# A PEER layer on one core: 384 instead of 448 tokens computed densely, their outputs summed over all experts in PSUM, 192 instead of 128 tokens gathered

### What does this kernel compute?

```
q = (xb @ w_pq).reshape(PEER_BLOCK, PEER_HEADS, 2, D_KEY // 2)
s = jnp.einsum('thpd,hpnd->thpn', q, sub_keys)
s_top, i_top = lax.top_k(s, PEER_TOPK)
...
f_s, f_pos = lax.top_k(cand, PEER_TOPK)
e_idx = jnp.take_along_axis(cidx, f_pos, axis=-1)
g = jax.nn.softmax(f_s, axis=-1)
act = jax.nn.gelu(jnp.einsum('thkd,td->thk', peer_u[e_idx], xb))
return jnp.einsum('thk,thkd->td', g * act, peer_v[e_idx])
```

### Which lines change?

ND goes from 448 to 384 (three full tiles, NG = 6 pieces of gates). The gathered tokens are now `FULL` (the last 128, 128 slots each) and `HALF` (64 tokens, 384 to 447). The HALF tokens stand twice on the partitions: rows 0 to 63 take their slots 0 to 63, rows 64 to 127 their slots 64 to 127, so they need 64 gathers for each of peer_u and peer_v. A step has 12 slots, two of FULL and one of HALF in turn, and six landing buffers. Two small DMAs move half of HALF's choices to the other partitions.

In the outputs the roles are swapped: the gated activations (128 tokens) are stationary, peer_v is the moving operand, 512 columns wide, and the result stands by token rows in six PSUM banks (0 to 5), which accumulate over all 128 expert blocks and are read once, after the loop. The activations use banks 6 and 7. The 8 evictions of a step are gone; the scale by gate2 is done once at the end on VectorE, from rows that PE and ScalarE build early (`gate_rows`). peer_v comes in its natural layout, one block a DMA, into four buffers; the gates of a step come in one DMA of 1024-byte runs in place of two of 512-byte runs. PE takes activations and outputs in turn by block.

```diff
-ND = T - P
-PTILES = [(t * P, min(P, ND - t * P)) for t in range((ND + P - 1) // P)] + [(ND, P)]
+PTILES = [(0, P), (P, P), (2 * P, P), (3 * P, CHUNK), (T - P, P)]
+NDT = 3
+ND = NDT * P
+HALF, FULL = NDT, NDT + 1
+LAST_ORDER = (FULL, 0, 1, 2, HALF)
-PER = 2 * SLOTS // NGR
+PER = 12
-EARLY_AT = (7, 7, 1, 4, 1, 5, 1, 1, 5)
+EARLY_AT = (6, 6, 1, 5, 1, 5, 1, 7)
 CHOOSE_AFTER = {1: 2, 3: 3, NG - 1: NPT - 1}
-GB = 4
+GB = 6
...
+            def outputs(g, e, edge=None):
+
+                pe.wait_ge(s["galo"], g(GROUP, e + 1))
+                pe.wait_ge(s["vlo"], g(GROUP, e + 1))
+                begin, end = edge == "first" and e == 0, edge == "tail" and e == 3
+                for t in range(NDT):
+                    c = slice(t * P, (t + 1) * P)
+                    for h in range(2):
+                        d = slice(h * 512, (h + 1) * 512)
+                        out = ps[:, 2 * t + h, :]
+                        mm(out, ga_hi[:, e, c], v_hi[:, e % 2, d], begin, False)
+                        mm(out, ga_hi[:, e, c], v_lo[:, e % 2, d], False, False)
+                        ins = mm(out, ga_lo[:, e, c], v_hi[:, e % 2, d], False, end)
+                ins.then_inc(s["fmm"], 1)
...
             def pe_step(g, par, half, edge=None):
+                before = g.plus(-1)
                 if edge != "tail":
...
+                    activations(g, par, 0)
+                if edge != "first":
+                    outputs(before, 2, edge)
+                if edge != "tail":
+                    activations(g, par, 1)
+                if edge != "first":
+                    outputs(before, 3, edge)
+                if edge != "tail":
+                    activations(g, par, 2)
+                    outputs(g, 0, edge)
+                    outputs(g, 1, edge)
...
             def slot_op(g, par, half, u):
 
                 dve.wait_ge(s_g[u % GB], g(PER // GB * 16, u // GB * 16 + 16))
+                h2_rows, f_rows = (h2_half, f_half) if u % 3 == 2 else (h2_full, f_full)
...
             def dve_step(g, par, half, edge=None):
...
+                u_low(g, par, 1)
...
+                slots(0, 1)
+                weighted(g, par, 0)
+                slots(2, 3)
+                u_low(g, par, 2)
+                weighted_low(g, 0)
+                v_low(g, 0)
+                slots(4)
+                weighted(g, par, 1)
+                slots(5, 6)
+                weighted_low(g, 1)
+                v_low(g, 1)
+                slots(7, 8)
+                weighted(g, par, 2)
+                weighted(g, par, 3)
+                if edge != "last":
+                    u_low(after, 1 - par, 0)
+                slots(9)
+                weighted_low(g, 2)
+                weighted_low(g, 3)
+                v_low(g, 2)
+                slots(10, 11)
...
             def gathering_h2():
...
+                t0 = PTILES[HALF][0]
+                f(h2_half[:].rearrange("p (k c t) -> p k c t", c=2, t=HB),
+                  h2T[:, :, t0:t0 + HB].unsqueeze(2).to_broadcast([P, KD, 2, HB])).then_inc(s["h2te"], 1)
+                for i, to in enumerate((h2_full, h2_half)):
+                    act.wait_ge(s["h2t"], i + 1)
+                    f(to[:], ps[:, 4 + 2 * i:6 + 2 * i, :].rearrange("p b n -> p (b n)")).then_inc(s["h2te"], 1)
```

More of the change, by code:

```diff
@@ L102 @@
 WIDTH = dict(ada=KD, ada2=KD, ada3=KD, ada4=KD, w_in=KD, w_in2=KD, w_uq=QK, w_o=KD, w_pq=KD)
+SH1, SC1, GT1, SH2, SC2, GT2 = (KD * i for i in range(6))
 def wait(eng, sem, value):
@@ L298, in build @@
+        gb2 = at("gb2", [P, 2, D], B)
         ident = consts[:, C_ID:C_ID + P]
@@ L898, in pe_step, with activations @@
+            def activations(g, par, j):
+                w = (par + j) % 2
+                pe.wait_ge(s["ulo"], g(EARLY, j + 1))
+                wait(pe, s["ag"], g(EARLY, j - 1))
+                for k in range(KD):
+                    c = slice(k * P, (k + 1) * P)
+                    ins = three(ps[:, 6 + w, 0:ND], (w_hi[:, w, c], w_lo[:, w, c]),
+                                (act_hi[:, k, 0:ND], act_lo[:, k, 0:ND]), k, KD)
+                ins.then_inc(s["amm"], 1)
             def pe_step(g, par, half, edge=None):
+                before = g.plus(-1)
@@ L1266, in conditioning @@
                 ins.then_inc(s["mod"], 1)
-            SH1, SC1, GT1, SH2, SC2, GT2 = (KD * i for i in range(6))
             conditioning(0, 2 * KD, ps[:, 0, 0:4 * KD])
@@ L1622, in dve_step @@
                 before, after = g.plus(-1), g.plus(1)
-                for j in range(EARLY if edge != "tail" else 1):
-                    if edge != "tail":
-                        if j < EARLY - 1:
-                            u_low(g, par, j + 1)
-                        elif edge != "last":
-                            u_low(after, 1 - par, 0)
-                    if j > 0:
-                        weighted(g, par, j - 1)
-                        weighted_low(g, par, j - 1)
-                    elif edge != "first":
-                        weighted(before, 1 - par, EARLY - 1)
-                        weighted(before, 1 - par, EARLY)
-                        v_low(before, 3)
-                        weighted_low(before, 1 - par, EARLY - 1)
-                        weighted_low(before, 1 - par, EARLY)
-                    if j == 1 and edge not in ("last", "tail"):
-                        indices(0 if edge == "turn" else g(1, 1) if half == 0 else g(1, 1 - NGR // 2), 1 - par)
-                    if edge != "tail" and j > 0:
-                        slot_op(g, par, half, j - 1)
@@ L1643, in dve_step, with slots @@
-                for d in range(KD):
-                    if edge != "first":
-                        dve.wait_ge(s["fmm"], g(KD, d + 1 - KD))
-                        wait(dve, s["fe"], g(KD, d + 1 - 2 * KD))
-                        v.scalar_tensor_tensor(x0T[:, d, 0:ND], ps[:, 2 + d % 4, 0:ND], mod[:, GT2 + d, 0:1],
-                                               x0T[:, d, 0:ND], ALU.mult, ALU.add).then_inc(s["fe"], 1)
-                    if edge != "tail" and d % 2 == 0 and d >= 2:
-                        v_low(g, d // 2 - 1)
-                    if edge != "tail" and d in (0, 1, 3, 4, 5, 7):
-                        slot_op(g, par, half, 2 + (0, 1, 3, 4, 5, 7).index(d))
+                def slots(*us):
+                    for u in us:
+                        slot_op(g, par, half, u)
@@ L1654, in dve_step @@
+                if edge != "first":
+                    v_low(before, 3)
                 if edge == "tail":
                     return
+                u_low(g, par, 1)
+                if edge != "last":
+                    indices(0 if edge == "turn" else g(1, 1) if half == 0 else g(1, 1 - NGR // 2), 1 - par)
+                slots(0, 1)
[4 more added lines that the diff above has]
+                v_low(g, 0)
```

456 lines of the change are left out of this document (248 added, 208 removed).

### Where does the old version spend its time?

The page is one execution under the profiler, slowest core; times in us unless marked ns, Lnnn a source line. Parts: engine busy times, 40 slices in busy tenths (PEclk is TensorE's granted clock), DMA queues, the critical chain, the costliest instruction groups (busy, mean ns, idle before and its releaser), DMA issues.

```text
span 2120.6 us, 30695 instructions
## 1 busy us (share of the span) xinstructions
PE 1957.8 (92%) x10275; PEld 1703.3 (80%) x10275; DVE 1499.1 (71%) x2951; ACT 703.3 (33%) x959; POOL 654.7 (31%) x514
## 2 busy tenths in 40 slices
PE   7899888896999988887999999999999999999995
PEld 2899535574998877876999999999899999999984
DVE  3434324636889799885777777878787878788785
ACT  1322234212124655753233323233333323232331
POOL 1124100103324755743233322323132332333222
PEclk9899999998999999998999999999999999999997
DMA  8121130413214435358787878787778777787851
GB/s 276 60 68 59 55 130 0 159 54 126 70 54 134 154 138 211 127 212 285 250 266 255 266 253 270 247 271 258 257 257 265 260 263 269 264 278 248 275 182 65
DMA packets 159005, 402.41 MB, mean 190 GB/s; under 512 B 12384, under 2 KB 77936, under 8 KB 157904
## 3 DMA queue, kind: packets, MB, share of 16 engines
q1 hardware_dynamic: 120080, 260.08, 35.8%
q0 software_dynamic: 38848, 141.34, 20.6%
HBM read 361.44 MB, written 39.93 MB: 189 GB/s over the span
## 4 chain that ended last, share of the span: by engine, by line
PE 83%; DVE 6%; ACT 4%; DMA 3%; issue 2%; POOL 2%; ACTq 0%; POOLq 0%; DVEq 0%; SPq 0%
PE ps L596 82%; ACT piece L945 2%; DMA w_raw<-peer_uT 2%; ACT prob L945 0%; POOL e_lo L551 0%; DVE tmp L1274 0%; DMA consts_sb<-consts 0%; DMA gath<-peer_u,idx 0%; POOL act_lo L502 0%; PE ps L795 0%; DVE stats L1690 0%; DVE x0T L1252 0%; ACT cond L945 0%; DVE rowmax L1394 0%; DVE x0T L1457 0%
## 5 line engine op out<-in xcount | busy, mean ns | idle before, releaser
L596 PE MATMUL ps<-act_hi,w_hi 128*128 128x448 f32 (+1 forms) x1496 | 505.7, 338 | 50.6 <-POOL w_lo L495 18.1
L596 PE MATMUL ps<-act_lo,w_hi 128*128 128x448 f32 (+1 forms) x1496 | 500.8, 335 | 0.0
L596 PE MATMUL ps<-act_hi,w_lo 128*128 128x448 f32 (+1 forms) x1496 | 500.8, 335 | 0.0
L596 PE MATMUL ps<-ga_hi,v_hi 128*128 128x448 f32 x1024 | 376.7, 368 | 5.2 <-DVE ga_lo L1598 5.2
L596 PE MATMUL ps<-ga_hi,v_lo 128*128 128x448 f32 x1024 | 376.4, 368 | 0.0
L596 PE MATMUL ps<-ga_lo,v_hi 128*128 128x448 f32 x1024 | 376.3, 368 | 0.0
L596 PEld LDWEIGHTS ps<-act_hi,w_hi 128*128 128x128 f32 x1496 | 285.3, 191 | 65.8 <-POOL w_lo L495 18.2
L596 PEld LDWEIGHTS ps<-act_lo,w_hi 128*128 128x128 f32 x1496 | 285.2, 191 | 13.5
L596 PEld LDWEIGHTS ps<-act_hi,w_lo 128*128 128x128 f32 x1496 | 284.9, 190 | 13.1
L945 ACT ACTIVATE v_hi<-w_raw 128x1024 fp32r<-128x1024 f32 x128 | 135.7, 1061 | 449.4 <-PE ps L596 392.8
L583 POOL DMA_INDIRECT gath<-peer_v,idx x128 | 164.6, 1286 | 382.2 <-DVE f_tok L1619 356.0
(11 more groups left out here) (236 smaller groups left out, 2701.9 us busy)
## 6 DMA issues: line engine op xcount, KB each, us to landing
w_raw<-peer_vq SPq DMA_DIRECT2D x128, 512.0 KB, 5.1
w_raw<-peer_uT SPq DMA_DIRECT2D x96, 512.0 KB, 6.4
dense_gates<-piece SPq DMA_DIRECT2D x7, 4096.0 KB, 12.1
g_in<-dense_gates SPq DMA_DIRECT2D x64, 448.0 KB, 5.9
w_raw<-ada SPq DMA_DIRECT2D x48, 512.0 KB, 4.4
u_third<-peer_uT SPq DMA_DIRECT2D x32, 512.0 KB, 8.0
w_raw<-w_in SPq DMA_DIRECT2D x17, 512.0 KB, 3.5
w_raw<-w_pq SPq DMA_DIRECT2D x16, 512.0 KB, 3.5
```

The source lines that it names most:

```text
L596: return nc.tensor.matmul(out, lhsT, rhs, start=start, stop=stop)
```

### How fast was the old version?

| | |
|---|---|
| three runs | 2110.6, 2113.08, 2142.34 us (median 2113.08) |
| profiled execution | 2122.43 us, its span 2120.6 us |
| mean granted TensorE clock | 0.965 of 2.4 GHz |
| busy | PE 92%, DVE 71%, ACT 33%, POOL 31% of the span |

### What was predicted before the run?

The prediction took DMA, at 30.7 us a step, to bound the loop: 2122.4 us less 123 in the loop and 24 outside gives 1975, by the median's 0.9956 1967 us, range 1915 to 2055.

### Faster or slower?

Change in run time: -9.3%.

The changed kernel takes **1925.94 us** in the median of four executions (1924.61 to 1944.42), the kernel before in the same comparison 2121.14 us (2110.6 to 2142.34): a ratio of 0.907, 95% interval 0.901 to 0.912. The profiled execution took 1925.81 us.

The account below looks back on a forecast made before the run.

Parts of the forecast that it names:

- the first rival: Main loop: PE stays the bound at 29.6 us a step, 1931 us by the median; chance 0.17.
- The step that was mis-sized: Main loop: DMA needs 30.7 us a step for 10.94 MB, saving 123 us; ends 28.9 and 33.2 us a step.
- The 0.7 us: Main loop: time per step in which the DMA queues run dry, added to 30.0 us of transfers.
- Rate by share: Main loop: 260 GB/s at DMA share 0.79 taken as 329 GB/s at share 1, giving 33.2 us a step.
- the stretches of 8 us at 349 and 382 GB/s: Stretches with all DMA engines busy, read as 31.3 and 28.6 us a step; their middle, 30.0 us, was taken.
- the lead of 10 us: Main loop: with six landing buffers a gather is issued at least 10 us ahead of its slot.
- Gates stage: Before the loop: one piece of gates fewer and fewer, narrower early groups save 30 us; ends -13 and -44.
- the 3 us for narrower early groups: Gates stage: early groups narrower by 24 x 64 columns, 0.64 us each, save 3 of a possible 11 us.
- The 8 us at the start of the stage: Gates stage: two early groups fewer before the first piece save 8 of 13 us between DVE ready and PE's start.
- Loop start: First step: outputs of blocks 0 and 1 to do there, but 12 slots in front: -5 us, ends -12 and +5.
- Tail: After the last matmul: nine more 1024-column operations, 11 us, less sixteen small ones, some 3: +8 us, ends +4 and +12.
- The slower rival: Main loop: late gathers stop DVE, PE idles and its clock falls; 37 us a step, 2166 us by the median; chance 0.05.

Follow-up runs that it names:

- v_stationary: Changed kernel with the output matmuls' old roles (peer_v stationary, 384 token columns moving), no evictions in the loop; 1951.2 us, first `w_lo` to span's end +3.8 us.
- dma_more2: Changed kernel plus 1.44 MB a step of loads that nothing reads, a pair issued twice a step; 1991.4 us, first `w_lo` to span's end +64.6 us.
- dma_more: Changed kernel plus two loads a step, 0.72 MB, that nothing reads; 1947.5 us, first `w_lo` to span's end -0.4 us.
- pe_less: Changed kernel without the low-high product of the outputs, 24 of 144 matmuls a step; 1889.9 us, first `w_lo` to span's end -53.9 us.
- pe_dve_less: pe_less with the four HALF slots of a step multiplying only 128 of 1024 columns; 1865.5 us, first `w_lo` to span's end -60.7 us.

### Why the prediction came out as it did

The forecast was 1967 us with a range of 1915 to 2055; the kernel takes 1926. Direction and range hold, but not what was to bound the loop: what happened is the first rival, PE alone at 29.6 us a step, which was put at 1931 us and given 0.17. The range holds because it took that rival in.

- **The step that was mis-sized** is DMA's: 30.0 us for 10.94 MB and 0.7 us of dry queues, 30.7 us a step, with ends at 28.9 and 33.2. Measured: 27.1 us at the ceiling of 403 GB/s, below the lower end (28.9 is PE's figure; the rows alone gave DMA 28.6), and no dry queue to add to it, so DMA is not the bound and a step is PE's 29.1 us: 32 x 1.6 = 51 us, as much as the whole error in the profiled time, 1975 against 1925.81. The 0.7 us had no working behind them: 0.08 of a step would have been 2.4. That the other terms nearly cancel is luck: the gaps that went (-11.6) stand against a gates stage, a loop start and a tail that came out some 13 us worse than forecast. Two readings misled me. Rate by share, 260 GB/s at 0.79, is no capacity: the same quotient is 329 there, 378 at a share of 1.01 and 391 at 1.03, so share and rate did not grow together here. And the stretches of 8 us at 349 and 382 GB/s were full by share and still not at the ceiling.
- The Trainium skill, "DMA: Bandwidth & Descriptors", section Bandwidth: of its two figures I cited only the 358 GB/s, by which PE could not have kept its step. The same section says that this is the share of a core whose neighbour streams too, and gives 425 GB/s for one core alone with 16 MB. The runs here, on one core, pass the first and stop 5% short of the second: 403 GB/s.
- **PE**: 179 and 232 ns for 384 and 512 columns, 29.6 us, was forecast. The row of 384-column matmuls has 173.9 ns over the loop (926.29 us / 5328 in v_stationary), which leaves 230.4 for 512; together 29.1 us, between the two pitches that I gave.
- **DVE**: 26.0 us busy and some 3 us of waits were forecast, measured 26.3 and 27.1 us in the two halves, with waits for ScalarE of 2.7 and 1.0. In the second half the slots take 1281 ns, not the 1216 of the row that I used. That DVE hides with little left is shown: 2.0 to 2.2 us in the mean.
- **Gathers**: they take 8.3 us, three more than before, and at most 11.3, over the lead of 10 us that I gave as the least; between 1020 and 1380 us no slot waited all the same. So six buffers cover them, and the run with four shows that four do not.
- **Gates stage**: -30 us and +3 for `gathering_h2` were forecast, measured -20.4 for both. PE's long piece of `w_pq` begins at 516.58 us instead of 514.68, but 1.0 of these 1.9 us stands already ahead of `gathering_h2` (the block of `w_pq` before it begins at 506.47 instead of 505.47), so `gathering_h2` costs 0.9 and not 3. The stretch with the piece of gates that is gone is 18.7 us shorter, nearly the 19.6 reckoned for the piece; the 3 us for narrower early groups do not show. One term is missing there: the two early groups that no longer stand before the first piece are still computed, behind it, where `EARLY_AT` now has 20 groups instead of 18, and the prediction gave them no time. The 8 us at the start of the stage didn't come: with six early groups instead of seven PE is done before VectorE has chosen the first tile, and waits for it (us, times, longest):

```profile
PE ps L869 <- DVE chosen L1628: 5.9, 1, 5.9
```

- **Loop start**: -5 forecast, +0.6 measured. **Gaps**: the two in the earlier trace rows that went, 11.6 us, have no term in the prediction; they were read and not counted, and only the first is where the gathers change tables, the second (5.2 us) stands ahead of the last outputs. **Tail**: +8 forecast, +8.9 measured.
- The slower rival, a PE that idles and loses its clock, did not come: 1.00 in the whole loop. Its mechanism shows in dma_more2, where late loads make PE wait up to 5.8 us at a time and the clock is 0.96 in one stretch.

### What carries over to other kernels?

A rate divided by a busy share was here below what the DMA path could do, at every share; to learn whether a loop has room, add a load that nothing reads until the time moves. Where one engine bounds a loop, ask at once for the next two: here PE's 29.1 us stood over 27.1 and 27.2, so speeding up PE alone would win 7% of a step and no more. At a place where several loads start together, a wait that was taken away uncovered the next one, twice; only the edit that also put SP's queue there in order of need paid.

### What was new about the hardware?

- The DMA engines of one core held 403 to 404 GB/s for hundreds of microseconds (dma_more, pe_less, pe_dve_less), with gathers of 4 KB rows in one queue and packets of 1 to 4 KB in the other, and showed a share of 1.03 there. At a share of 0.99 to 1.01 they still had 5 to 8% in reserve (372 to 382 GB/s in the changed kernel).
- Gathers that found the engines at that ceiling landed after 8.9 us (dma_more, pe_less) to 10.1 us (pe_dve_less) in the median between 1020 and 1380 us, against 8.3 at 381 GB/s in the changed kernel: a full path made them at most 1.8 us later.
- A PEld that is busy for 180.00 of 180 us is no sign that weight loads bound: the matmuls there come every 173 ns, 13 over their columns, and the changed kernel's loop, where PEld has a tenth of its time free (368.25 of 410 us), has in the mean 15.5 over theirs (202.2 against 186.7 ns for 448 columns).
